# W_o products, residual norm and transposes of the first 1024 rows placed among the long dense heads' groups

### Which function is being tuned?

```python
xn = rms_norm(h, norm_mix_g)
proj = jnp.einsum('bsd,de->bse', xn, w_in)
qa, ka, va, c_q, c_kv, k_rope = jnp.split(proj, cuts, axis=-1)
...
out_a = dilated_attention(qa, ka, va, rel_bias).reshape(b, s, WIDTH_A)   # 8 heads of 64
...
out_b = causal_block_attention(qb, kb, vb).reshape(b, s, WIDTH_B)        # 8 heads, dense causal softmax
mixed = jnp.concatenate([out_a, out_b], axis=-1)
h = h + jnp.einsum('bse,ed->bsd', mixed, w_o)                            # 1024 x 1024
hn = rms_norm(h, norm_ffn_g)
hid = jnp.square(jax.nn.relu(jnp.einsum('bsd,df->bsf', hn, w_ff1)))      # 1024 x 4096
h = h + jnp.einsum('bsf,fd->bsd', hid, w_ff2)
```

### What does the change do?

The W_o products, residual addition, norm and transposes of row blocks 0 to 7 are ordered among the groups of the long dense heads: from the 37th group on, each row block has 26 groups; one matmul of 512 columns stands in each of the first 16, the transposes in the last. Their products go to the fourth PSUM pair (banks 6 and 7), so the scores of the long heads turn between two pairs instead of three, and the heads' own transposes use the fourth pair as well. The sum of squares of these blocks is a multiplication and a reduction on VectorE instead of a ScalarE pass with accumulation; the logarithm is ordered five groups after the last product, the exponential six. The W_o load is issued whole before the first load of W_ff1, and the first six residual tiles are loaded seven heads earlier in the list. In the last stage row blocks 8 to 15 remain; the first seven of eight products of blocks 8 and 9 are ordered ahead of the last head's transposes.

```diff
+EARLY = 8
+EARLY_AT, EARLY_STEP = 36, 26
...
+    def mixed_rows(i, at):
+        half, f = at // 8, at % 8
+        if f == 0:
+            b = 6 + half
+            u = O.use(b)
+            bank[i, half] = (b, u)
+            ready = last_use.get(3) if half == 0 or i == 0 else None
...
+        b, u = bank[i, half]
+        O.add("wm", i, half, f, b, u, ready_of[i, half])
+        if f == 7:
+            O.add("we", i, half, b, u)
+            if half:
+                O.add("hy", i)
+                O.later(5, lambda: O.add("hl", i))
+                O.later(6, lambda: O.add("hr", i))
+
+    def rows_back(i):
+        u = O.use(6)
+        O.add("htr", i, 6, u, last_use.get(3))
+        last_use[3] = ("w", u + 1)
...
-        banks = SPB if kind == "b" else SPA
+        banks = SPB if kind == "b" and not M else SPA
...
+        i, at = divmod(k - second - EARLY_AT, EARLY_STEP)
+        if k < len(groups) and 0 <= i < EARLY:
+            if at < 16:
+                mixed_rows(i, at)
+            elif at == 18 and (k - second - lag) // 64 > turned - 4:
+                turn_back(False, 1)
+                turned += 1
+            elif at == 25:
+                rows_back(i)
...
-bring(("b", 15, 1), ("lx",))
+bring(("b", 9, 1), ("lx",))
...
 def order_ffn(O):
-    for i in range(16 + 3):
+    begun = {}
+    for i in range(EARLY, EARLY + 2):
+        for half in range(2):
+            begun[i, half] = O.ring("wo", PB)
+            O.add("wo", i, half, *begun[i, half], 0, 7)
+    O.settle()
+    for i in range(EARLY, 16 + 3):
         if i < 16:
             for half in range(2):
-                b, u = O.ring("wo", PB)
-                O.add("wo", i, half, b, u)
+                if (i, half) in begun:
+                    O.add("wo", i, half, *begun[i, half], 7, 8)
+                else:
+                    O.add("wo", i, half, *O.ring("wo", PB), 0, 8)
             O.add("hx", i)
...
-        if i in (5, 9, 13):
-            O.add("w2", i // 4 - 1)
+        if i in (9, 11, 13):
+            O.add("w2", (i - 9) // 2)
...
+            if t[0] == "hl":
+                i = t[1]
+                q.wait_ge(h_ss, i + 1)
+                q.wait_ge(hs_done, i - 1)
+                ss, ln = (small[:, 4 * (i % 2) + v:4 * (i % 2) + v + 1] for v in range(2))
+                e.activation(out=ln, in_=ss, func=AF.Ln, scale=1.0 / 1024.0, bias=EPS).then_inc(h_ln, 1)
...
+            if k == "hy":
...
+                e.tensor_tensor(out=hsq, in0=wt[i % 6], in1=wt[i % 6], op=ALU.mult).then_inc(h_sq, 1)
+                q.wait_ge(h_sq, i + 1)
+                e.tensor_reduce(out=small[:, 4 * (i % 2):4 * (i % 2) + 1], in_=hsq, axis=AXX, op=ALU.add).then_inc(h_ss, 1)
...
-                    if g < 2:
-                        cs = slice(g * 512, (g + 1) * 512)
+                    for half in range(2 if g == 0 else 0):
+                        cs = slice(half * 512, (half + 1) * 512)
                         e.dma_start(out=Wo3[:, :, cs], in_=w_o[:, cs].rearrange("(k p) c -> p k c", p=128)).then_inc(wo_in, 16)
```

More of the change, by code:

```diff
@@ L317, in order_attention, with turn_back @@
             fi[f] = O.nth("fb" if kind == "b" else "fa")
-    def turn_back(end):
+    def turn_back(end, M):
         t = O.nth("tq")
+        if M:
+            O.add("tq", t, 3, last_use.get(3))
+            last_use[3] = ("t", t + 1)
+            O.later(1 if end else 2, lambda: O.add("tc", t, 3))
+            return
         p = 3 if end else SPB[turns["b"] % len(SPB)]
@@ L326, in turn_back @@
         O.later(1 if end else 2, lambda: O.add("tc", t, p))
+    def mixed_rows(i, at):
[6 more added lines that the diff above has]
+            if half:
+                last_use[3] = ("w", bank[i, 0][1] + 1)
+            ready_of[i, half] = ready
+        b, u = bank[i, half]
+        O.add("wm", i, half, f, b, u, ready_of[i, half])
+        if f == 7:
+            O.add("we", i, half, b, u)
+            if half:
+                O.add("hy", i)
[5 more added lines that the diff above has]
+        last_use[3] = ("w", u + 1)
+    bank, ready_of = {}, {}
     def score(k):
@@ L356, in value @@
             end = k == len(groups) - 1
-            if h % 2:
-                O.later(1 if end else 3, lambda: turn_back(end))
+            if h % 2 and not M:
+                O.later(3, lambda: turn_back(False, 0))
+            elif end:
+                O.later(2, lambda: turn_back(True, 1))
         elif last and kind == "f":
@@ L366, in value @@
             O.later(14, lambda: O.add("fm", d, M, h))
+    second = next(k for k in range(len(groups)) if groups[k][0] == "b" and groups[k][2])
+    turned = 4
     score(0)
@@ L419, in order_ffn @@
 def order_ffn(O):
-    for i in range(16 + 3):
+    begun = {}
[5 more added lines that the diff above has]
+    for i in range(EARLY, 16 + 3):
         if i < 16:
             for half in range(2):
-                b, u = O.ring("wo", PB)
-                O.add("wo", i, half, b, u)
+                if (i, half) in begun:
+                    O.add("wo", i, half, *begun[i, half], 7, 8)
+                else:
+                    O.add("wo", i, half, *O.ring("wo", PB), 0, 8)
             O.add("hx", i)
-        if i >= 3:
+        if i >= EARLY + 3:
             b, u = O.ring("T", TB)
-            O.add("htr", i - 3, b, u)
+            O.add("htr", i - 3, b, u, None)
         O.turn()
-        if i in (5, 9, 13):
-            O.add("w2", i // 4 - 1)
+        if i in (9, 11, 13):
+            O.add("w2", (i - 9) // 2)
     for g in range(3, 8):
@@ L515, in build_program @@
         rb_in, oh_in, eb_done = sem("rb_in"), sem("oh_in"), sem("eb_done")
-        ust_out, tt_dve, tt_act = [sem(f"ust_out{i}") for i in range(2)], sem("tt_dve"), sem("tt_act")
+        ust_out, h_sq = [sem(f"ust_out{i}") for i in range(2)], sem("h_sq")
         prep, trig_done, tab_done = sem("prep"), sem("trig_done"), sem("tab_done")
@@ L644, in build_program @@
                     Q=KV[i]["Q"] if i < 2 else Qx[i - 2]) for i in range(4)]
+        osb = [A.f32(1024, parts=65) for _ in range(NOSB)]
         pb3 = [r3(A.b16(1024), 512) for _ in range(6)]
-        osb = [A.f32(1024, parts=65) for _ in range(NOSB)]
         obq3 = [r3(A.b16(1024), 128) for _ in range(2)]
@@ L678, in build_program @@
         wt = [late[:, i * 1024:(i + 1) * 1024] for i in range(6)]
+        xs_e = [W2b3[:, i, :] for i in range(2)]
+        hsq = W2b3[:, 2:4, :].rearrange("p a b -> p (a b)").bitcast(F32)
         A.top = base
@@ L826, in pair_ready @@
             if ready:
-                q.wait_ge({"e": e_done, "o": oc_done, "q": oq_done, "t": tq_done}[ready[0]], ready[1])
+                q.wait_ge({"e": e_done, "o": oc_done, "q": oq_done, "t": tq_done, "w": free[6]}[ready[0]], ready[1])
         def head_buf(load):
@@ L936, in pe_a @@
                     mm.then_inc(tq_full, 1)
+                elif k == "wm":
+                    _, i, half, f, b, u, ready = t
+                    if f == 0:
+                        q.wait_ge(fm_done, 2 * (n_div - 2))
+                        q.wait_ge(tq_done, 4)
+                        q.wait_ge(wo_in, 32)
+                        q.wait_ge(free[b], u)
+                        pair_ready(q, ready)
+                    mixed = (mixA3 if f < 4 else mixB3)[:, f % 4, i * 128:(i + 1) * 128]
+                    mm = e.matmul(ps[b], lhsT=mixed, rhs=Wo3[:, f, half * 512:(half + 1) * 512],
+                                  start=(f == 0), stop=(f == 7))
+                    if f == 7:
+                        mm.then_inc(full[b], 1)
                 else:
@@ L941, in w2_rows, with xs_of @@
             return W2a3[:, f, :] if f < 8 else W2b3[:, f - 8, :] if f < 24 else W2c3[:, f - 24, :]
+        def xs_of(i):
+            return (xs_e if i < EARLY else xs_c)[i % 2]
         def pe_c(q, e, t):
@@ L945, in pe_c @@
             if k == "wo":
-                _, i, half, b, u = t
+                _, i, half, b, u, f0, f1 = t
                 q.wait_ge(e_done, n_groups)
                 q.wait_ge(fm_done, 2 * n_div)
-                q.wait_ge(tq_done, 8 if i >= 8 else 4)
+                q.wait_ge(tq_done, 8 if f1 == 8 else 7)
                 q.wait_ge(wo_in, 32)
-                q.wait_ge(free[b], u)
-                for f in range(8):
+                if f0 == 0:
+                    q.wait_ge(free[b], u)
+                for f in range(f0, f1):
                     mixed = (mixA3 if f < 4 else mixB3)[:, f % 4, i * 128:(i + 1) * 128]
@@ L955, in pe_c @@
                                   start=(f == 0), stop=(f == 7))
-                mm.then_inc(full[b], 1)
+                if f1 == 8:
+                    mm.then_inc(full[b], 1)
             elif k == "htr":
-                _, i, b, u = t
-                q.wait_ge(oc_done, n_out)
-                q.wait_ge(oq_done, 32)
+                _, i, b, u, ready = t
+                if i < EARLY:
+                    pair_ready(q, ready)
+                else:
+                    q.wait_ge(oc_done, n_out)
```

(47 more changed lines are left out.)

### What does the profiler show before the change?

The page is one execution under the profiler, slowest core; times in us unless marked ns, Lnnn a source line. Parts: engine busy times, 40 slices in busy tenths (PEclk is TensorE's granted clock), DMA queues, the critical chain, the costliest instruction groups (busy, mean ns, idle before and its releaser), DMA issues.

```text
span 1424.3 us, 26200 instructions; the slowest of 8 cores (1413.5 to 1424.3 us)
## 1 busy us (share of the span) xinstructions
PE 1227.8 (86%) x8730; PEld 638.2 (45%) x8888; DVE 492.5 (35%) x916; ACT 737.2 (52%) x1341; POOL 244.8 (17%) x294
## 2 busy tenths in 40 slices
PE   2878888888987767999787787898999999999998
PEld 1344444444443444444454554454444444444443
DVE  6535445445543333442111111364312411411420
ACT  3545645655555977777799999533301301310310
POOL 4152151151160301254220000032000000000000
PEclk9998999999998999999999999999999999999999
DMA  9973973864669840343699314289611011002001
GB/s 196 175 116 87 153 102 96 156 94 109 75 82 158 255 94 24 106 137 105 133 147 178 86 44 132 88 231 232 101 60 60 0 45 74 1 30 89 1 30 59
DMA packets 106755, 147.54 MB, mean 104 GB/s; under 512 B 35389, under 2 KB 79421, under 8 KB 105856
## 3 DMA queue, kind: packets, MB, share of 16 engines
q1 hardware_dynamic: 77296, 104.90, 32.9%
q0 software_dynamic: 29328, 40.96, 16.3%
HBM read 126.00 MB, written 45.89 MB: 121 GB/s over the span
## 4 chain that ended last, share of the span: by engine, by line
PE 67%; ACT 14%; issue 7%; DVE 4%; SPq 3%; DMA 2%; POOL 1%; ACTq 0%; DVEq 0%; another core or an unknown queue 0%; POOLq 0%
PE pp L974 16%; PE pp L984 15%; ACT arena L1113 9%; PE pp L884 5%; PE pp L954 4%; PE pp L735 4%; PE pp L721 4%; PE pp L897 3%; PE pp L743 3%; PE pp L857 2%; PE pp L807 2%; PE pp L862 2%; PE pp L925 2%; PE pp L702 1%; PE pp L710 1%
## 5 line engine op out<-in xcount | busy, mean ns | idle before, releaser
L1113 ACT ACTIVATE arena<-pp,arena 128x1024 bf16<-128x1024 f32 (+7 forms) x384 | 294.3, 924 | 22.1 <-PE pp L884 14.6
L1139 ACT ACTIVATE arena<-pp 128x512 f32<-128x512 f32 x128 | 76.4, 597 | 316.1 <-PE pp L974 314.4
L974 PE MATMUL pp<-arena 128*128 128x512 bf16 x1003 | 223.1, 382 | 1.1
L984 PE MATMUL pp<-arena 128*128 128x512 bf16 x1004 | 220.6, 379 | 1.1
L884 PE MATMUL pp<-arena 128*128 128x512 bf16 (+3 forms) x587 | 170.9, 355 | 53.8 <-ACT arena L1113 37.9
L974 PEld LDWEIGHTS pp<-arena 128*128 128x128 bf16 x1024 | 100.8, 98 | 122.5 <-issue 3.3
L984 PEld LDWEIGHTS pp<-arena 128*128 128x128 bf16 x1024 | 100.2, 98 | 120.8
L925 PE MATMUL pp<-arena 128*128 128x65 bf16 x2176 | 132.7, 196 | 19.1 <-DVE arena L1370 6.3
L925 PEld LDWEIGHTS pp<-arena 128*128 128x128 bf16 x2176 | 114.6, 99 | 73.1 <-issue 23.4
L1411 DVE TENSOR_TENSOR arena<-arena 128x512 bf16<-128x512 f32 x128 | 88.7, 693 | 137.3 <-ACT arena L1139 137.3
L721 PE MATMUL pp<-arena 128*128 128x512 bf16 x368 | 92.5, 395 | 13.6 <-DVE arena L1243 6.3
(11 more groups left out here) (159 smaller groups left out, 1470.1 us busy)
## 6 DMA issues: line engine op xcount, KB each, us to landing
arena<-xr SPq DMA_DIRECT2D x48, 512.0 KB, 9.2
arena<-w_ff POOLq DMA_DIRECT2D x16, 1024.0 KB, 26.2
h_d<-arena SPq DMA_DIRECT2D x16, 512.0 KB, 8.9
arena<-h_d SPq DMA_DIRECT2D x16, 512.0 KB, 3.6
out<-arena SPq DMA_DIRECT2D x16, 512.0 KB, 2.6
vf_d<-arena SPq DMA_DIRECT2D x128, 32.5 KB
va_d<-arena SPq DMA_DIRECT2D x8, 520.0 KB
vb_d<-arena SPq DMA_DIRECT2D x8, 520.0 KB, 15.8
```

The costliest lines, as they stand in the source:

```text
L974: mm = e.matmul(ps[b], lhsT=W13[:, kk, f * 128:(f + 1) * 128], rhs=hnT4[:, c, kk, :], start=(kk == 0), stop=(kk == 7))
L984: mm = e.matmul(ps[b], lhsT=hid3[:, f, j * 128:(j + 1) * 128], rhs=w2_rows(f)[:, half * 512:(half + 1) * 512], start=(f == 0), stop=(f == 31))
L1113: e.activation(out=pf[:, i0 * 128:1024], in_=pairs[p][:, i0 * 128:1024], func=AF.Exp, scale=rkB3[:, n, h:h + 1]).then_inc(e_done, 1)
L1139: e.activation(out=rl[n % 2], in_=ps[b], func=AF.Relu).then_inc(free[b], 1)
```

### How long did it take before?

| what | value |
|---|---|
| time, median of 3 runs | 1423.91 us (1423.12 to 1428.98) |
| the profiled execution: its time | 1425.9 us |
| its span in the trace (slowest core; the cores: 1413.5 to 1424.3) | 1424.3 us |
| TensorE busy | 1227.8 us (86%) |
| ScalarE busy | 737.2 us (52%) |
| VectorE busy | 492.5 us (35%) |
| GpSimd busy | 244.8 us (17%) |
| chain that ended last, by engine | PE 67%, ACT 14%, issue 7%, DVE 4% |

### What did the forecast say?

ScalarE was taken to bound the long heads, TensorE the W_o stretch behind them. Saving 32.7 us there, less 17 given back (about 20, partly overlapping), is some 16 us: 1408 us, range 1397 to 1419.

### Did it help?

The edit cost 0.53% of the run time.

| | before | changed |
|---|---|---|
| time, median of 17 runs each | 1422.62 us | 1430.22 us |
| ratio, with 95% interval | | 1.0053 (1.0044 to 1.0062) |
| span of the profiled execution, slowest core | 1424.3 us | 1427.4 us |
| the long heads, median of 8 cores | 219.7 us | 258.1 us |
| last exponential to first FFN product, median of 8 cores | 69.3 us | 38.3 us |

What follows compares the result with a forecast made beforehand.

Steps and rivals of the forecast that it cites:

- The last stage loses 31.2 us of row blocks and a gap of 1.5 us: W_o stretch, set by TensorE: eight blocks of 3.90 us leave; products of blocks 8 and 9 before the last transposes fill 1.5 us.
- The products fit into TensorE's slack in full groups, and cost 3 us in narrow ones: Long heads: full group takes ScalarE 1.005 us, TensorE 0.68, so a 0.22 us matmul fits; narrow groups cost 3 us in all.
- Two score pairs cost 5 us, at the first full scores of each head: Each head's first full scores wait for the last narrow exponential: about 0.6 us per head, 5 us.
- Late triangles and late logarithms 5 us, transposes 2 us: Long heads: VectorE's 5 us more per row block makes triangles and logarithms late, 5 us; groups carrying transposes cost 2 us.
- W_o and the residual tiles land in time: Long heads: the loads of W_o and residual tiles should land before the 37th group.
- The way to the other side: VectorE's long operations delay triangles, value products, scores 3 us per block; 38 us back, 1429 us; 0.14 within 0.5%, 0.04 slower.

### Why was the prediction wrong?

It forecast 1408 us (1397 to 1419); the kernel took 1430.22 us, slower than before by a ratio of 1.0053 (1.0044 to 1.0062).

**The main cause.** The moved row blocks bring VectorE about 5 us of work each (two additions of 0.69 us, a square of 1.23, a reduction of 1.22, a copy of 1.23), and it was ordered right in front of what the heads' in-order engines need next. That made the long heads 21.9 of 38.4 us longer, by three waits, and each was taken away on the chip: ScalarE's logarithm, five groups behind the last product, waiting for the reduction (7.3 us of the heads went when it read an older sum); the next block's first product waiting for the copy out of the bank it shares with the transposes (6.3 us went with the transposes in another bank); and the triangles and normalisations of the heads queued behind the square and reduction (8.1 us more went when, with the first two gone, these were cut to 128 of 1024 columns). An estimated 0.6 to 4 us of the 38.4 us came through TensorE's granted clock, whose mean in the heads fell from 0.98 to 0.95 with the waits and was back at 0.99 when all three were gone. With the first two waits gone by ordering and bank alone, and the computation whole, the kernel took 1420.06 us, a ratio of 0.9946 (0.9928 to 0.9963) to before.

Point by point:

- *The last stage loses 31.2 us of row blocks and a gap of 1.5 us.* Nearly right: from the last exponential to the first FFN product it went from 69.3 to 38.3 us, 31.0 less. The gap ahead of the last head's transposes was filled, but another came behind them: TensorE stood 0.94 us for VectorE's copy of these transposes and 0.37 us for its next addition.
- *The products fit into TensorE's slack in full groups, and cost 3 us in narrow ones.* Right that they fit: with 96 of the 128 early products left out the heads took 259.2 us on a core where the changed kernel had 258.0, so no cost of theirs shows; the 3 us in narrow groups were not seen.
- *Two score pairs cost 5 us, at the first full scores of each head.* Wrong place and half the size. With two pairs alone in the kernel before, the narrow groups cost 10 us, up to 0.25 to 0.3 us in every second group; the first full groups lost nothing. That kernel's heads grew by 19.9 us in all, the rest mostly where the heads' own transposes take a turn in the two pairs, which the changed kernel avoids.
- *Late triangles and late logarithms 5 us, transposes 2 us.* This is the step that failed. Late triangles and late logarithms were named and mis-sized, and the wait for the copy out of the transposes' bank was not in the sum: the three waits for VectorE came to 21.9 us, where the prediction had 7. The prediction had VectorE's 5 us per block and the five groups in hand, but did not lay them side by side: 3.4 us from the addition to the sum, against five groups that last 5 us where they are full and about 2 us at a head's end (0.37 to 0.57 us each). And it did not look at which bank the transposes and the next product use.
- *W_o and the residual tiles land in time.* Right, though the tiles were loaded six heads earlier in the list, not seven. No early product and no addition waited for a load in the heads of the changed kernel.
- *The way to the other side: VectorE holds up triangles, value products and scores by 3 us per block, 38 us given back, 1429 us.* It had a share of the 0.18 left to a kernel within 0.5% of before or slower, and it is close to what happened: 38.4 us given back and 1430.22 us. That its sum fits so well is in part luck: triangles and normalisations were one of three waits and worth 8.1 us, not 24, and the logarithm and the bank made up most of the difference.

The Trainium skill, page "Perfetto Trace Analysis", section "Matmuls" under "Optimizing Tensor Performance", says that independent matmul groups should rotate through PSUM banks so that the evacuation of one overlaps the next group's matmuls. The trace agrees: with the transposes in the bank of the next row block's first product TensorE stood 6.2 us for seven copies, with them in the other bank 0.0 us.

### What carries over to other kernels?

Moving work from a stage that one engine bounds into another engine's slack is paid for by every queue that the work passes through: here the engine with the slack absorbed the products (the heads were no shorter with three quarters of them left out), and most of the cost came from a third, hardly loaded engine (VectorE, busy for 28 of 220 us before), whose long operations stood in order before small ones that the heads needed. Before such a move, follow one moved block through all engines, and set the time from its last product to each result beside the length of the groups it is ordered behind, where they are shortest. The PSUM pair given away cost 0.01 us in full groups of 1024 columns and up to 0.28 us in every second narrow one; ScalarE's busy share did not show it.

### What did the runs show of the hardware?

A fed row of exponentials runs faster than one of them lasts. In the kernel before, the 16 exponentials of 256 columns in the long heads last 649 ns in the mean, and their places in a head follow each other every 0.39 to 0.42 us; with two pairs they last 473 ns and come on average every 0.52 us (0.67 and 0.37 us by turns). From the list of groups by shape, kernel before (core 4) and then with two pairs (core 1):

```profile
L1113 ACT ACTIVATE arena<-pp,arena 128x256 bf16<-128x256 f32 x16 | 8.2, 649 | 0.0
```

```profile
L1113 ACT ACTIVATE arena<-pp,arena 128x256 bf16<-128x256 f32 x16 | 7.6, 473 | 1.6 <-PE pp L925 1.0 <-PE pp L884 0.6
```

In the fed row the recorded spans overlap (649 ns at a period of about 0.4 us); with two pairs every second one no longer does (0.67 us to the next). So the mean length of an operation fell in the slower kernel, and the idle time does not tell all that was lost: over the narrow shapes from 896 columns down it adds up to 5.8 us with two pairs, where the intervals grew by 10 us.
